# Attention turns that pair the two key-value heads, and a key direction left unscaled in one operand

### What does this kernel compute?

```python
# attention, prompt: blocks of 128 queries against 256 keys, H = 2 kv heads, G = 4 query heads of each
s = jnp.einsum("bnqhgd,bnkhd->bnhgqk", qb, kw) * ATT_SCALE
p = sink_softmax(s, mask, sinks)
o = jnp.einsum("bnhgqk,bnkhd->bnqhgd", p, vw)
...
# RWKV-7: the key direction, normalised per head, enters the scan twice
kk = heads(k * wt["k_k"][l])
kk = kk / jnp.maximum(jnp.sqrt(jnp.sum(kk * kk, -1, keepdims=True)), 1e-12)
new_state, y = wkv7_scan(state, rh, wh, kh, vh, -kk, kk * ah)   # a = -kk, b = kk * ah
...
sa = jnp.einsum("bhij,bhj->bhi", S, a_t)
S = S * w_t[:, :, None, :] + sa[..., None] * b_t[:, :, None, :] + v_t[..., None] * k_t[:, :, None, :]
```

### What does the change do?

A prompt turn now takes two query heads of both key-value heads, instead of four query heads of one: scores alternate between rows 0 to 63 and rows 64 to 127 of the operands and go to two banks; the products with the values alternate between output partitions 0 to 63 and 64 to 127, 256 columns each where they had 512. The evacuation is 128x256 where it was 64x512. The operand `a` keeps the key direction without its scale, and `b` is divided by the sum of squares (a reciprocal read from PSUM, capped at 1e24 in the product) where both had been divided by the root; the square root on ScalarE and the maximum on VectorE are gone. A head sum no longer waits for the mix of the tile beside it. The last pair's `prep_a` and square stand at k = 10, its reciprocal at k = 11, its first head sum behind tile 19, and the rest of its preparation in `wy` round 0.

```diff
                 if n < 8:
-                    nb, kv = n // 2, n % 2
-                    r = slice(kv * 64, kv * 64 + 64)
-                    for g in range(4):
-                        ins = mm(ps[:, 3 + g // 2, (g % 2) * 256:(g % 2) * 256 + 256],
-                                 qT[r, g, nb * P:(nb + 1) * P], kT[r, nb * P:(nb + 2) * P], start=True, stop=True)
+                    nb, pair = n // 2, n % 2
+                    for g in range(2):
+                        for kv in range(2):
+                            r = par_rows(kv)
+                            ins = mm(ps[:, 3 + kv, g * 256:g * 256 + 256], qT[r, 2 * pair + g, nb * P:(nb + 1) * P],
+                                     kT[r, nb * P:(nb + 2) * P], start=True, stop=True)
...
-                    mm(ps[r, 5, :], Vt[:, nb, r], PT[:, 0, :], start=True, stop=False)
-                    ins = mm(ps[r, 5, :], Vt[:, nb + 1, r], PT[:, 1, :], start=False, stop=True)
+                    for kb in range(2):
+                        for kv in range(2):
+                            ins = mm(ps[par_rows(kv), 5, 0:256], Vt[:, n // 2 + kb, par_rows(kv)],
+                                     PT[:, kb, kv * 256:kv * 256 + 256], start=kb == 0, stop=kb == 1)
...
                 pe.wait_ge(sem(("hsum_in_a", "hsum_in_b")[n % 2]), n // 2 + 1)
-                if n < 6:
-                    pe.wait_ge(sem("mixed"), 2 * (6 + n // 2 * 3 + n % 2))
...
+            head_sum(6)
...
-                if q == 1:
-                    head_sum(6)
+                if q == 0:
                     head_sum(7)
...
-                    ins = A(mixA[r, :, nb * P:(nb + 1) * P], ps[r, 5, :].rearrange("p (g t) -> p g t", g=4), ACT.Copy)
+                    ins = A(mixA[:, 2 * pair:2 * pair + 2, nb * P:(nb + 1) * P],
+                            ps[:, 5, 0:256].rearrange("p (g t) -> p g t", g=2), ACT.Copy)
...
-            def prep_norm(j):
-                act.wait_ge(sem("hsum_ps"), 2 * j + 1)
-                A(SQ[:, 0, 0:NP_], ps[:, 7, :], ACT.Sqrt)
-                T.up(A(SQ[:, 0, NP_:NT], ps[:, hsum_bank(2 * j), 0:NS], ACT.Sqrt), "norm_read")
...
-                    if k >= 3 and k % 3 == 0:
-                        prep_norm(k // 3 - 1)
+                    if k in (2, 5, 8, 10):
+                        prep_square(k // 3)
                     if k % 3 == 2:
-                        prep_square(k // 3)
                         prep_exps(k // 3)
...
                 if 0 in parts:
-                    dve.wait_ge(sem("norm_read"), j + 1)
-                    T.link(TSc(s, s, 1e-12, None, ALU.max), "dve_step")
-                    T.link(dve.reciprocal(s, s), "dve_step")
+                    T.up(TT(B4[:, j, :], B4[:, j, :], A4[:, j, :], ALU.mult), "dve_step")
+                    dve.wait_ge(sem("hsum_ps"), 2 * j + 1)
+                    dve.reciprocal(s[:, 0:NP_], ps[:, 7, :])
+                    T.link(dve.reciprocal(s[:, NP_:NT], ps[:, hsum_bank(2 * j), 0:NS]), "norm_read")
                 if 1 in parts:
-                    T.link(TT(A4[:, j, :], A4[:, j, :], s, ALU.mult), "dve_step")
-                    T.link(TT(B4[:, j, :], B4[:, j, :], A4[:, j, :], ALU.mult), "dve_step")
+                    dve.wait_ge(sem("dve_step"), T.n["dve_step"])
+                    T.link(STT(B4[:, j, :], s, 1e24, B4[:, j, :], ALU.min, ALU.mult), "dve_step")
...
-                    if k % 3 == 2:
+                    if k in (2, 5, 8):
                         prep_a(k // 3)
                     if k >= 3 and k % 3 == 0:
-                        prep_b(k // 3 - 1, range(2))
+                        prep_b(k // 3 - 1, range(1))
                     if k >= 4 and k % 3 == 1:
-                        prep_b(k // 3 - 1, range(2, 5))
+                        prep_b(k // 3 - 1, range(1, 5))
                         prep_c(k // 3 - 1)
+                    if k == 10:
+                        prep_a(3)
+                    if k == 11:
+                        prep_b(3, range(1))
...
-                if q == 1:
+                if q == 0:
                     prep_c(3)
...
-                    if q == 1:
-                        prep_b(3, (l - 1, ))
+                    if q == 0:
+                        if l > 1:
+                            prep_b(3, (l - 1, ))
```

More of the change, by code:

```diff
@@ L1515, in wy @@
                 act.wait_ge(sem("tok_act"), 2 * q + 1)
-                if q == 1:
-                    prep_norm(3)
                 def rhs(g):
@@ L1742, in row_max @@
                 if n < 8:
-                    nb, kv = n // 2, n % 2
+                    nb, pair = n // 2, n % 2
                     m = C("band")[:, 256 * (nb > 0):256 * (nb > 0) + 256].unsqueeze(1).to_broadcast([P, 4, 256])
                     T.link(TT(Sn, ps[:, 3:5, :].rearrange("p a (g w) -> p (a g) w", g=2), m, ALU.add), "s_read")
-                    sink = par[:, SINK + 4 * kv:SINK + 4 * kv + 4]
+                    sink = par[:, SINK:SINK + 8].rearrange("p (k g) -> p k g", k=2)[:, :, 2 * pair:2 * pair + 2]
                 else:
@@ L1754, in row_max @@
                 T.link(dve.tensor_reduce(st[:, 0, :], Sn, AX, ALU.max), "dve_step")
-                f = (lambda a: a) if n < 8 else (lambda a: a.rearrange("p (k b) -> p k b", k=2))
+                f = lambda a: a.rearrange("p (k b) -> p k b", k=2)
                 T.link(TT(f(st[:, 0, :]), f(st[:, 0, :]), sink, ALU.max), "dve_step")
```

### Where does the old version spend its time?

How to read it: one execution, slowest core, us unless ns; L and a number is a source line. 1 busy time by engine, 2 the same in 40 slices (tenths; PEclk the granted TensorE clock), 3 DMA queues, 4 the chain that set the end, 5 groups by cost and what they waited for, 6 DMA issues and landing times.

```text
span 875.3 us, 15637 instructions
## 1 busy us (share of the span) xinstructions
PE 776.1 (89%) x6843; PEld 477.1 (55%) x6843; DVE 364.1 (42%) x684; ACT 181.4 (21%) x396; POOL 70.2 (8%) x84
## 2 busy tenths in 40 slices
PE   6999999999998799987999953999999999999830
PEld 5777776666688789975644541444334433443210
DVE  1000377877555755536655557200000000000976
ACT  2321234435133222240300010011111111111200
POOL 0030000000000000004240001000000000103230
PEclk9999999999979999998999965999999999999975
DMA  5892111000070000000069512799889998999862
GB/s 196 281 382 75 58 49 49 24 1 1 23 209 3 3 16 4 4 3 1 17 200 420 222 37 72 301 425 352 332 342 428 428 403 346 426 404 398 327 240 106
DMA packets 36314, 166.52 MB, mean 190 GB/s; under 512 B 13572, under 2 KB 16132, under 8 KB 29844
## 3 DMA queue, kind: packets, MB, share of 16 engines
q1 hardware_dynamic: 26432, 130.33, 38.8%
q0 software_dynamic: 7280, 25.96, 8.1%
q10 hardware_dynamic: 2532, 9.21, 2.7%
HBM read 143.65 MB, written 21.87 MB: 189 GB/s over the span
## 4 chain that ended last, share of the span: by engine, by line
PE 76%; DVE 11%; DMA 6%; issue 3%; ACT 3%; POOL 1%; ACTq 0%; POOLq 0%; DVEq 0%
PE ps L1292 18%; PE ps L762 16%; PE ps L1315 9%; PE ps L1172 7%; PE ps L970 2%; PE ps L954 2%; DMA arena<-expert_rows,smalli 2%; PE ps L988 2%; PE ps L942 1%; PE ps L1278 1%; PE ps L809 1%; DVE arena L1801 1%; PE ps L917 1%; PE ps L781 1%; DMA expert_rows<-arena 1%
## 5 line engine op out<-in xcount | busy, mean ns | idle before, releaser
L1292 PE MATMUL ps<-arena 128*32 128x512 f32 (+2 forms) x800 | 183.3, 595 | 1.9 <-issue 1.0
L762 PE MATMUL ps<-arena 128*128 128x256 f32 (+1 forms) x640 | 164.2, 414 | 1.6 <-DVE arena L1701 1.6
L762 PEld LDWEIGHTS ps<-arena 128*128 128x128 f32 x640 | 121.0, 192 | 36.8 <-issue 1.9
L1292 PEld LDWEIGHTS ps<-arena 128*32 128x32 f32 (+2 forms) x800 | 68.0, 139 | 108.2 <-issue 106.9
L1315 PE MATMUL ps<-arena 128*32 128x512 f32 (+2 forms) x400 | 93.2, 601 | 6.6 <-ACT arena L1631 6.6
L2192 DVE TENSOR_TENSOR arena<-arena,ps 128x512 f32<-128x512 f32 x13 | 8.9, 688 | 159.7 <-PE ps L1292 159.7
L1315 PEld LDWEIGHTS ps<-arena 128*32 128x32 f32 (+2 forms) x400 | 33.5, 140 | 57.7 <-issue 50.8
L1172 PE MATMUL ps<-arena 128*128 128x512 f32 (+1 forms) x160 | 62.9, 594 | 0.0
L1172 PEld LDWEIGHTS ps<-arena 128*128 128x128 f32 (+1 forms) x160 | 26.0, 178 | 33.0 <-issue 32.4
L2198 DVE COPY arena<-ps 128x512 f32<-128x512 f32 x13 | 9.0, 691 | 65.3 <-PE ps L1315 65.3
L635 POOL DMA_INDIRECT arena<-x_rows,smalli x13 | 12.3, 947 | 290.0 <-PE ps L1278 206.9
(11 more groups left out here) (350 smaller groups left out, 1034.2 us busy)
## 6 DMA issues: line engine op xcount, KB each, us to landing
arena<-in_w_gate SPq DMA_DIRECT2D x16, 2048.0 KB, 10.2
arena<-in_w_up SPq DMA_DIRECT2D x16, 2048.0 KB, 13.4
arena<-in_w_down SPq DMA_DIRECT2D x16, 2048.0 KB, 17.1
arena<-in_win SPq DMA_DIRECT2D x20, 512.0 KB, 3.7
expert_rows<-arena POOLq DMA_DIRECT2D x15, 512.0 KB, 11.9
expert_rows<-arena ACTq DMA_DIRECT2D x10, 512.0 KB, 9.8
arena<-in_wo SPq DMA_DIRECT2D x1, 4096.0 KB
arena<-in_x_prompt ACTq DMA_DIRECT2D x4, 512.0 KB, 6.6
```

The source lines that it names most:

```text
L762: ins = mm(ps[:, bank_of[part, ct], 0:n], ring[:, ct % RING, k, :], xT[:, k, lo:lo + n], start=k == 0, stop=k == KT - 1)
L1292: ins = mm(ps[lo:hi, bank, :], xgT[b % 2][:, k, lo:hi], W[place(nm, x)][:, k, :], start=k == 0, stop=k == KT - 1)
```

### How fast was the old version?

| | before |
|---|---|
| median of 3 runs | 878.27 us (875.3 to 880.53) |
| the profiled execution, its own time | 877.14 us |
| its span | 875.3 us |
| mean granted TensorE clock | 0.947 |
| TensorE busy | 776.1 us (89%) |
| VectorE busy | 364.1 us (42%) |
| ScalarE busy | 181.4 us (21%) |
| TensorE share of the chain that ended last | 76% |
| VectorE share of the chain that ended last | 11% |
| TensorE, VectorE busy in 120 to 150 us | 29.48, 22.45 us |
| TensorE, VectorE busy in 150 to 180 us | 29.24, 24.78 us |
| TensorE, VectorE busy in 180 to 210 us | 28.70, 22.81 us |
| TensorE, VectorE busy in 270 to 300 us | 23.27, 18.61 us |

### What happened to the run time?

Change in run time: -2.4%.

The changed kernel takes 856.41 us in the median (855.48 to 857.55), against 876.95 us (875.3 to 880.53) for the kernel before on the same chip: 20.5 us less, a ratio of 0.9761 with a 95% interval of 0.9724 to 0.9798. The forecast was 858.8 us, in a range of 851 to 867. The profiled execution took 857.55 us, its span is 855.7 us, and its mean granted clock of TensorE is 0.947, as before.

The account below looks back on a forecast made before the run. TensorE was taken as the bound beside tiles 8 to 19. Terms 15 + 4 + 3 - 1 made 21 us, less 1 to 2 for VectorE: 19.5 us, giving 858.8 us, 851 to 867 in 8 of 10 cases.

Parts of the forecast that it names:

- The halving of the products: Attention scores and value products beside tiles 8 to 19: alternating array parts halves both, 7 us plus 8 us, 15 together.
- what leaves TensorE leaves the end: Beside tiles 8 to 19: TensorE is the bound, busy 28.7 to 29.5 us of every 30, so its savings reach the end.
- VectorE nearly full: Beside the tiles: VectorE needs about 11 us of a tile lasting about 12, costing 1 to 2 us of the gain.
- The head sums' idle time: TensorE's 4.7 us idle before the head sums, for the mix and the square root, should mostly go: 4 us.
- The last pair's place: Round 1's reciprocal, holding 64x64 products 3.20 us, moves beside the projection's end: 3 us gained, about 1 lost in round 0.
- neutral: Small steps that filled round 1 fill round 0 instead, with no net effect on the time.
- Later stages only shift: Stages behind the tiles and rounds start earlier but neither gain nor lose time.
- What would have returned all of the gain: Tiles and round 0: row halves don't overlap, values overlap partly, VectorE paces and delays round 0: 879 us; slower given 0.02.

### Why was the prediction right, and where its reasons were not?

**The main cause.** The time fell by 20.5 us, most of it because a turn's score and value products now use both halves of TensorE's array at once: with every moment counted once, their busy time went from 31.4 us (15.9 + 15.5) to 17.8. With everything else of the change kept and only the attention turn of before put back, the kernel took 871.65 us, 15.2 us more, and its last projection product started 13.9 us later. The value products cut to half the width but kept on one half of the array took 15.5 us, as before, instead of 8.7, and left the time at 877.8 us (one run). So neither their size nor their number is the reason.

**The halving of the products, forecast at 15 us: right in its mechanism, a little too large, too narrow in its reason.** The products shrank by 13.6 us. I had taken the value products for 16.8 us by adding two lines that count their overlap twice; they took 15.5. I had also read 229 ns for an expert product on a 32-wide tile off a line that mixes three widths. Kept apart, the line shows this:

```profile
L1292 PE MATMUL ps<-arena 128*128 128x512 f32 x224 | 99.5, 601 | 1.9 <-issue 1.0 <-ACT arena L1618 0.9
...
L1292 PE MATMUL ps<-arena 128*64 128x512 f32 x192 | 42.0, 593 | 0.0
L1292 PE MATMUL ps<-arena 128*32 128x512 f32 x384 | 41.9, 592 | 0.0
```

That is 444, 219 and 109 ns each: twice as many at once on halves, four times on quarters. It bears the forecast out better than the number I used.

I had written that products which alternate between parts of the array overlap. With both products of one head first and then both of the other, they took the same 9.1 and 8.7 us and the kernel 856.3 us. In such a turn the second instruction starts 13 ns behind the first, where on one half it starts 320 ns behind. So it looks as if it were the other head's, though three more of the first head's stand before it in the program; the trace does not name the half. It is enough that both halves are in the same short run of instructions. The Trainium skill ("TensorE: Matmul & The Clock Gate", Part 3: Packing small matmuls) says that products on different row groups run concurrently with starts some 4 ns apart; the trace agrees that they run concurrently, with starts 7 ns apart. It also says that products start strictly in program order; the start at 13 ns speaks against that here, as far as the half can be told from the gaps.

**That what leaves TensorE leaves the end: true of the whole change only.** The attention turn alone took 7.3 us off, the rest of the change alone 5.6, both together 20.5. With the turn alone, VectorE stood 10.0 us for ScalarE's square roots, as before, the head sums' wait for the mix behind it grew from 2.6 to 6.9 us, and the granted clock fell to 0.95 and 0.94 where it had been 1.00. The last projection product started 6.4 us earlier than before with the turn alone and 3.5 with the rest alone. With the turn, the new arithmetic and the dropped wait, but the last pair at its old place, it was 16.9, and 17.4 in the whole change. As the dropped wait for the mix is worth almost nothing by itself (see the next paragraph), this points to the arithmetic without the root. With the root also went ScalarE's table loads (ACT_TABLE_LOAD, 1.28 us each, at the lines of the root and of the exponentials): eight between 95 and 300 us before, one after. That it is the root and not the rest of the new arithmetic is argued: no run took out the root alone. I had called VectorE nearly full and charged 1 to 2 us for it. It was nearly full (28.15 us busy of 30 between 120 and 150 us), but beside the tiles no head sum waited for it.

**The head sums' idle time, 4 us: the size right, the cause of 2.6 us of it wrong.** It fell from 4.7 to 0.2 us. I had put 2.6 of it down to the wait for the mix, which the change drops. With that wait put back in the changed kernel the time is 857.51 us, 1.1 more and within the spread, and no head sum waits for the mix. What removed it is that VectorE gets to the mix in time, most likely because it no longer waits for the root.

**The last pair's place.** I had counted 3 us for the 3.20 us that its reciprocal held TensorE in round 1, less 1 us for round 0; with the 2.1 us wait for the root in the same round, which stood in the head sums' 4 us, this makes 4. From the last projection product to the end of round 4 the change gained 5.3 us (5.1 lost up to the finished inverse of round 0, 10.4 gained behind it), so the sum of the two was near. Both parts were too small: round 0 got a head sum of 2.07 us at half clock and the small VectorE steps between its levels, which I had called neutral. With the last pair alone back in round 1 the kernel took 864.94 us, 8.5 more than the changed one. That is more than the 5.3, because there the reciprocal holds TensorE for 4.75 us where it had been 3.20, and the clock is at 0.50 for some 6 us behind it, which the kernel before did not show there: from the last projection product to the last product of round 4 this kernel takes 152.2 us, the kernel before 149.4 and the changed one 144.1.

**"Later stages only shift": nearly.** From the last product of round 4 to the end of the span the kernel before took 487.2 us and the one after 490.3. That stretch is the same program in all, and in the profiled executions of the six other variants it took 484.6 to 489.8 us. I take the 3.1 us for this spread, though 490.3 lies 0.5 us outside it; the cause is open.

**The sum.** 15 + 4 + 2 - 1.5 = 19.5 us was forecast and 20.5 measured, 19.6 in the spans of the profiled executions. The agreement to 1 us is in part luck. Up to the last projection product the forecast comes to about 16 us (15 for the products, 2 to 2.6 for the wait for the mix, less 1.5 for VectorE), and 17.4 came; for the rounds to about 4, and 5.3 came; for the later stages to nothing, and 3.1 were lost. What would have returned all of the gain was that row halves which share all columns do not overlap and that VectorE then sets the pace. The first did not happen. The second did in part in the kernel with the attention turn alone.

### What carries over to other kernels?

Where products use half of the array's rows or half of its output columns, put both halves into the same run of instructions; here two orders of four products, alternating or one half first, took the same time. Before adding busy times of several lines, look whether their instructions overlap. Before counting time saved on the bounding engine, look at what the engine behind it waits for: here about half of the gain did not arrive until the preparation, with its wait for a root on a third engine, was changed too. And put a long VectorE operation where TensorE has other work, since a stall costs its own length and can cost the clock after it.

### What did the runs show of the hardware?

- Two products on different row halves that both write all 128 output partitions, to two banks, run at the same time: starts 7 ns apart, eight instructions in 1.14 us instead of 1.99. So do two on different output halves of the same bank: 64 instructions in 8.7 us instead of 15.5.
- On one half, 64 instructions of 256 columns take 15.5 us, as 32 of 512 do.
- The experts' 512-column instructions cost 444 ns each on the whole array, 219 on halves of its output columns and 109 on quarters.
- The overlap does not need neighbours: with four instructions of one half ahead of four of the other in the program, the starts still came in pairs, 13 ns apart.
- A 4.75 us wait of TensorE was followed by a granted clock of 0.50 for about 6 us. A 3.20 us wait at one place was followed by it in one kernel and not in another. The clock also fell to 0.50 with TensorE counted as busy, behind a run of 32-column products, one every 0.23 us.
- VectorE's reciprocal took 3.35 us for 128x512 read from PSUM, where a product of 128x576 took 0.75.
